# Neighbourhood attention, the delta gates and all ten convolution tiles in one stage with the rest of the second projection, on single buffers and two projection banks

## The chip, the cores and the metric

The kernel runs on one core of a Trainium2 chip. The metric is device microseconds, from launch to end; less is better. A core has five engines that run side by side, each through its own list of instructions in order: TensorE (PE, matmuls and transposes; its weight loads show as PEld), VectorE (DVE), ScalarE (ACT), GpSimd (POOL) and SyncE (SP, which issues DMA transfers; ACT issues some too). They wait for each other on semaphores. TensorE writes into PSUM, 8 banks of 512 float32 per partition; the other data lives in SBUF.

## What is computed

Two blocks of a network on 1024 tokens of width 1024, all in float32: a first block of two layers, then one layer of a second block. The change lies in that last layer. Cut to what matters:

```python
h  = _rmsnorm(x, w['norm_w']) * (1.0 + scale[:, None]) + shift[:, None]       # 1024 tokens
hc = _rmsnorm(ctx, w['norm_w']) * (1.0 + scale_c) + shift_c                   # 256 context tokens
na_q, na_k, na_v, na_z, dn_qkv, dn_z, dn_b, dn_a, g_na, g_dn = _split_proj(h @ w['w_in'])
q = _rmsnorm(_heads(na_q, NA_HEADS), w['na_q_norm']) * NA_HEAD_DIM ** -0.5    # 8 heads of 64
k = _rmsnorm(_heads(na_k, NA_HEADS), w['na_k_norm'])
# neighbourhood attention: a query row of the 16 x 64 grid sees 8 grid rows plus all context keys
s_win = jnp.einsum('bqhd,bywhd->bhqyw', q_r, k_band) + bias[None]
s_ctx = jnp.einsum('bqhd,bchd->bhqc', q_r, kc)
pr = softmax(concatenate([s_win, s_ctx]));  o = pr @ concatenate([v_band, vc])
# delta branch, prepared: short convolution (3 taps), silu, l2norm of q and k, rope, gates
qkv = silu(_short_conv(qkv_raw, w['conv_w']));  q, k, v = split(qkv)
q, k = _rope_2d(_l2norm(q)), _rope_2d(_l2norm(k));  beta = sigmoid(b_raw);  g = -exp(A_log) * softplus(a_raw + dt)
# then the gated delta rule in both directions, and the merge of the two branches
```

## The kernel before

The program is a row of stages, each ended by a barrier of all engines. A stage holds one or more parts; each part is a Python generator per engine, which emits instructions and yields a due time. `together` merges the generators of a stage by due time, start + step x the number that was yielded: that merge alone fixes the order of every engine's list. A part's unit of time is a slot, one tile of the projection.

Five parts matter here.

- **The rest of the projection** (`Project` "proj2_rest"): 10 groups of 304 columns by 8 token tiles, 80 tiles. A tile is 24 matmuls (8 contraction tiles by three products of high and low parts, line 363). ACT splits off the high part of each weight group (L398), DVE the low part (L375), ACT copies each finished PSUM bank out (L409) and stores it (L417). A matmul tile may start when the copy of the tile `banks` earlier is done; before, banks = 4.
- **NaPrepare** (lines 1520 to 1600): normalises queries and keys of 10 token tiles on DVE, transposes them on PE (L1575), and stores them to `na_t` in DRAM.
- **DeltaGates**: a few small DVE and ACT operations on 160 columns.
- **DeltaPrepare** and **DeltaPrepareLate**: the convolution, silu, norm and rope of 10 token tiles in 3 parts, 30 units. The first class does the convolution in 5 DVE operations (L1930 to L1935), the second in 3 on DVE and 2 on POOL (L2026, L2029).
- **NaAttention** (class at lines 1603 to 1793): 64 steps, 4 pairs of heads by 8 query tiles by 2 heads. A step: scores on PE for both heads of a tile at once (L1677), bias added and row maximum on DVE (`biases`, L1724, L1725, L1730, L1731), exponentials on ACT (L1773), 6 or 7 transposes (L1702), copies to `wt` by ACT (L1787) and DVE (L1750), 6 or 7 value matmuls (L1690; each shows as two records), output scaled by DVE (`output`, L1740). Each pair of heads loads queries, keys, values and a bias table `bt`; POOL makes the edge table `b5` from it (L1659).

Before, there are two stages: first the projection's rest with the gates, 6 convolution tiles and NaPrepare, then, behind a barrier, the attention with 4 convolution tiles. In the second stage every load has two buffers, and the attention uses all 8 banks: 4 for scores, 2 for transposes, 2 for values.

## Time and profile before

| | |
|---|---|
| median of 3 runs | 3998.38 us (3995.93 to 4013.67) |
| profiled execution | 4015.34 us |
| its span, first to last instruction | 4013.5 us |
| PE busy | 3264.7 us, 81% |
| PEld busy | 2702.9 us, 67% |
| DVE busy | 2146.4 us, 53% |
| ACT busy | 1316.2 us, 33% |
| POOL busy | 528.5 us, 13% |

The busy shares of the page, in 40 equal slices of 100.3 us; each digit is tenths of a slice. The two stages lie in slices 25 to 32 (2459 to 3149 us).

```profile
PE   8999977649799999355588997988768698888599
DVE  3455548868335554697654112674668444444353
PEclk9999987769899999555798998999788789989799
```

How to read such rows: a group names line, engine, operation, output<-inputs, shape and count; then busy us, mean ns of one; then how long the engine had stood idle before them and which work released it. "granted clock" is the share of TensorE's full clock (2.4 GHz) that it was given, the low level being one half.

### The profile page before, as it was taken

The numbers are of one execution on the slowest core, as the hardware profiler recorded it, in microseconds if no ns is written. First come the engines' busy times: TensorE is split into PE (matmuls) and PEld (weight loads), VectorE is DVE, ScalarE is ACT, GpSimd is POOL, SyncE is SP. The second block draws the span as 40 slices with busy tenths as digits, with TensorE's granted clock in tenths as the row PEclk, the third lists the DMA queues.
The fourth block names the chain that finished last, engine by engine and source line by source line (L and its number), as shares of the span: only waits on it lengthen the run. The fifth ranks groups of instructions, "written<-read, shape, count | busy, mean of one in ns | idle before, by whom it ended". The sixth has DMA issues, their size and how long they took to land. (4 is left out here: it accounts for less than half of the span.)

```text
span 4013.5 us, 82607 instructions
## 1 busy us (share of the span) xinstructions
PE 3264.7 (81%) x36108; PEld 2702.9 (67%) x36108; DVE 2146.4 (53%) x3603; ACT 1316.2 (33%) x2374; POOL 528.5 (13%) x430
## 2 busy tenths in 40 slices
PE   8999977649799999355588997988768698888599
PEld 7988855534598888344338997987556577777244
DVE  3455548868335554697654112674668444444353
ACT  3133325524312333455223111332445222211441
POOL 0200005411010000364100000000111022211100
PEclk9999987769899999555798998999788789989799
DMA  4522222224344221321433223654321311110430
GB/s 134 174 86 74 68 78 65 74 103 126 118 145 129 76 76 36 83 55 33 154 118 117 85 85 116 200 170 142 120 90 41 102 43 46 38 43 17 178 113 32
DMA packets 270501, 379.80 MB, mean 95 GB/s; under 512 B 46389, under 2 KB 209517, under 8 KB 268792
## 3 DMA queue, kind: packets, MB, share of 16 engines
q1 hardware_dynamic: 168074, 261.54, 21.2%
q10 hardware_dynamic: 102066, 112.97, 8.1%
q8 instruction: 285, 4.67, 0.5%
q14 instruction: 76, 0.62, 0.1%
HBM read 257.46 MB, written 118.94 MB: 94 GB/s over the span
## 5 line engine op out<-in xcount | busy, mean ns | idle before, releaser
L363 PE MATMUL psum<-proj_w_low,h_high 128*128 128x344 f32 (+1 forms) x1984 | 662.0, 334 | 0.0
L363 PE MATMUL psum<-proj_w_high,h_low 128*128 128x344 f32 (+1 forms) x1984 | 654.4, 330 | 0.0
L363 PE MATMUL psum<-proj_w_high,h_high 128*128 128x344 f32 (+1 forms) x1984 | 653.3, 329 | 0.0
L363 PEld LDWEIGHTS psum<-proj_w_low,h_high 128*128 128x128 f32 x1984 | 374.3, 189 | 10.2 <-issue 4.5
L363 PEld LDWEIGHTS psum<-proj_w_high,h_high 128*128 128x128 f32 x1984 | 374.5, 189 | 6.5
L363 PEld LDWEIGHTS psum<-proj_w_high,h_low 128*128 128x128 f32 x1984 | 374.0, 188 | 4.5
L386 DVE COPY proj_y<-psum 128x344 f32<-128x344 f32 (+1 forms) x130 | 70.5, 542 | 426.2 <-PE psum L363 426.2
L363 PE MATMUL psum<-proj_rest_w_low,h_high 128*128 128x304 f32 x640 | 201.2, 314 | 40.4 <-DVE proj_rest_w_low L375 21.1
L1355 PE MATMUL psum<-w_out,merge_yt 128*128 128x512 f32 x512 | 227.4, 604 | 1.8 <-DVE merge_yt L1238 1.8
L409 ACT ACTIVATE proj_y<-psum 128x344 f32<-128x344 f32 (+1 forms) x130 | 62.3, 479 | 450.6 <-PE psum L363 437.6
L799 POOL TENSOR_TENSOR scan_d<-scan_b 128x384 f32<-128x384 f32 x112 | 124.1, 1108 | 627.1 <-DVE scan_b L640 615.9
L363 PE MATMUL psum<-proj_rest_w_high,h_low 128*128 128x304 f32 x640 | 198.4, 310 | 0.0
L1099 DVE COPY diff_wt<-psum 128x512 f32<-128x512 f32 x64 | 44.3, 692 | 287.4 <-PE psum L1045 287.4
L363 PE MATMUL psum<-proj_rest_w_high,h_high 128*128 128x304 f32 x640 | 198.0, 309 | 0.0
L1355 PEld LDWEIGHTS psum<-w_out,merge_yt 128*128 128x128 f32 x512 | 98.5, 195 | 121.4 <-issue 118.9
L1077 DVE TENSOR_REDUCE diff_nm<-psum 128x1 f32<-128x1024 f32 x128 | 156.3, 1221 | 7.0 <-PE psum L1022 6.4
L363 PEld LDWEIGHTS psum<-proj_rest_w_low,h_high 128*128 128x128 f32 x640 | 125.8, 197 | 42.5 <-DVE proj_rest_w_low L375 21.5
L1032 PEld LDWEIGHTS psum<-diff_v,diff_wt 128*128 128x128 f32 x1024 | 119.1, 191 | 49.8 <-issue 45.5
L1118 ACT ACTIVATE diff_w<-psum,diff_nm 128x1024 f32<-128x1024 f32 x128 | 141.6, 1114 | 22.0 <-DVE diff_nm L1078 17.5
L1022 PE MATMUL psum<-diff_kk,diff_q 64*128 64x512 f32 x512 | 130.1, 627 | 8.1 <-DMA diff_v<-proj 7.9
L1032 PE MATMUL psum<-diff_v,diff_wt 128*128 128x128 f32 x1024 | 131.2, 281 | 3.5 <-DVE diff_wt L1099 3.5
L2208 PE MATMUL psum<-delta_xt,delta_ym 64*64 64x32 f32 x3200 | 121.2, 220 | 12.6 <-issue 12.4
(408 smaller groups left out, 6876.5 us busy)
## 6 DMA issues: line engine op xcount, KB each, us to landing
proj_raw<-in_w_in SPq DMA_DIRECT2D x24, 1376.0 KB, 6.8
proj<-proj_y ACTq DMA_DIRECT2D x192, 172.0 KB, 1.9
delta_x<-dn_qkv SPq DMA_DIRECT2D x40, 384.0 KB, 5.2
proj<-proj_y ACTq DMA_DIRECT2D x68, 224.0 KB, 1.9
dn_prep_x<-proj SPq DMA_DIRECT2D x54, 256.0 KB, 3.5
proj_raw<-in_w_in SPq DMA_DIRECT2D x7, 1792.0 KB, 7.9
modulate_w<-in_mod_w SPq DMA_DIRECT2D x16, 768.0 KB, 4.7
merge_z<-proj SPq DMA_DIRECT2D x8, 1536.0 KB, 7.0
```

Of the source, the lines that this page charges most:

```text
L363: last = PE.matmul(self.ps[:, j % self.banks, 0:self.width], hp[:, kt, tokens], wp[:, c % 2, kt, :], start=kt == 0 and n == 0, stop=kt == ...
L386: V.tensor_copy(self.y[:, j % 4, :], self.ps[:, j % self.banks, 0:self.width]).then_inc(*self.copied[1].inc())
L409: S.activation(self.y[:, j % 4, :], self.ps[:, j % self.banks, 0:self.width], ACT.Copy).then_inc(*self.copied[0].inc())
L799: G.tensor_tensor(sides(d[:, 0], l, 0, h, 1), sides(b, l, h - 1, 3 * P + 1, 0), sides(b, l, 0, 3 * P + h, 1), ALU.subtract)
L1022: last = PE.matmul(ps[:, self.bank + 2 * cc + half, :], self.q[rows, s, t * P:(t + 1) * P], self.kk[rows, s, half * 512:(half + 1) * 512], ...
L1032: last = PE.matmul(self.out(), self.wt[:, z, j * P:(j + 1) * P], self.v[:, s, j, :], start=j == 0, stop=j == 7)
L1077: c(V.reduce_max(nm[:, z, cc:cc + 1], self.both(cc), axis=AX))
L1099: V.tensor_copy(self.wt[:, z, 512:1024], self.ps[:, self.bank + 5]).then_inc(*self.copied_v.inc())
L1118: S.activation(self.w[:, z, cc], self.both(cc), ACT.Exp, bias=self.nm[:, z, cc:cc + 1], scale=0.125, accum_out=self.sm[:, z, cc:cc + 1]).t ...
L1355: last = PE.matmul(ps[:, 4 * s + 2 + half], self.yt[:, s, j * P:(j + 1) * P], self.wo[:, j, half * 512:(half + 1) * 512], start=j == 0, st ...
L2208: return self.nc.tensor.matmul(out, left, right, start=start, stop=stop, tile_position=(64 * i, 64 * o))
```

## The change

The two stages become one. The projection's rest runs from slot 1 (80 tiles to slot 81); NaPrepare beside it from slot 1 at 0.6 slots per unit of its own time; the gates from slot 4; all 30 convolution units, now all in the form with two operations on POOL, from slot 20 at half a slot per unit of time; the attention from slot 23 at 0.9 slots per step. The projection keeps two PSUM banks, the attention six (banks 2 to 7) with the values' result in the bank that also takes transposes 5 to 7, and values, table, edge table and output have one buffer each. So a pair's table is loaded only once the biases of the pair before are done, and its values once the value matmuls of the pair before are. Steps are reordered: values of step n now follow the transposes of step n, and scores of step n+2 stand between the values of step n and the transposes of step n+1.

```diff
 class NaPrepare(Stage):
     def dve(self):
         V, c = self.nc.vector, self.k.vo.chain
+        yield -1
         V.wait_ge(*self.consts(1))
...
             if n >= NCTX:
                 S.dma_start(self.na_t[0, :, :, tok].rearrange("h p t -> p h t"), four(512)).then_inc(*stored.inc())
-        for s in range(2):
-            S.wait_ge(*self.stored[s](self.stored[s].total - 1))
 class NaAttention(Stage):
...
-        self.q, self.kk, self.v = t("q", [P, 2, T]), t("kk", [P, 2, T2]), t("v", [P, 2, NT2, P])
-        self.bt, self.b5, self.cr = t("bt", [P, 2, 2, 14, 64]), t("b5", [P, 2, 2, 10, 64]), t("cr", [P, 10])
+        self.q, self.kk, self.v = t("q", [P, 2, T]), t("kk", [P, 2, T2]), t("v", [P, NT2, P])
+        self.bt, self.b5, self.cr = t("bt", [P, 2, 14, 64]), t("b5", [P, 2, 10, 64]), t("cr", [P, 10])
-        self.wt, self.o = t("wt", [P, 2, 896]), t("o", [P, 2, NT, P])
+        self.wt, self.o = t("wt", [P, 2, 896]), t("o", [P, NT, P])
...
     def sp(self):
         for pair in range(4):
             g = pair % 2
-            yield 16 * pair - 15.75
+            yield 16 * pair - (11 if pair else 4)
+            if pair == 0:
+                for s in range(2):
+                    SP.wait_ge(*self.prepare.stored[s](self.prepare.stored[s].total - 1))
+                SP.dma_start(self.cr[:], self.a["c_rows"]).then_inc(*self.const.inc())
             if pair >= 2:
-                SP.wait_ge(*self.valued(16 * (pair - 1) - 1))
-                SP.wait_ge(*self.biased(16 * (pair - 1) - 1))
-                SP.wait_ge(*self.edged(pair - 2))
+                SP.wait_ge(*self.scored(16 * (pair - 1) - 1))
             SP.dma_start(self.q[:, g], self.na_t[0, pair, :, CTX:]).then_inc(*self.head[g].inc())
             SP.dma_start(self.kk[:, g], self.na_t[1, pair]).then_inc(*self.head[g].inc())
-            SP.dma_start(self.v[:, g, 0:NCTX], p2[1:1 + CTX, cols]...).then_inc(*self.head[g].inc())
-            SP.dma_start(self.v[:, g, NCTX:], p2[CTX + 2:CTX + 2 + T, cols]...).then_inc(*self.head[g].inc())
-            SP.dma_start(self.bt[:, g], self.bias[2 * pair:2 * pair + 2, :, 1:15, :]...).then_inc(*self.table[g].inc())
+            yield 16 * pair - (1.3 if pair else 4)
+            if pair:
+                SP.wait_ge(*self.edged(pair - 1))
+                SP.wait_ge(*self.biased(16 * pair - 1))
+            SP.dma_start(self.bt[:], self.bias[2 * pair:2 * pair + 2, :, 1:15, :]...).then_inc(*self.table.inc())
+            yield 16 * pair - (0.2 if pair else 4)
+            if pair:
+                SP.wait_ge(*self.valued(16 * pair - 1))
+            SP.dma_start(self.v[:, 0:NCTX], p2[1:1 + CTX, cols]...).then_inc(*self.value.inc())
+            SP.dma_start(self.v[:, NCTX:], p2[CTX + 2:CTX + 2 + T, cols]...).then_inc(*self.value.inc())
     def pool(self):
-            yield 16 * pair - 15.5
-            if pair >= 2:
-                G.wait_ge(*self.biased(16 * (pair - 1) - 1))
+            yield 16 * pair - (1.1 if pair else 3)
+            G.wait_ge(*self.table(pair))
+            if pair:
+                G.wait_ge(*self.biased(16 * pair - 1))
...
     def pe(self):
         def scores(n):
-            if n >= 2:
+            if n:
                 PE.wait_ge(*self.biased(n - 1))
                 PE.wait_ge(*self.context(n - 1))
...
         def values(n):
-            if n >= 2:
-                PE.wait_ge(*self.o_copied(n - 2))
-                last = PE.matmul(ps[:, 6 + z, 0:64], self.wt[...], self.v[:, g, kt, ...], ...)
+                last = PE.matmul(self.out(), self.wt[...], self.v[:, kt, ...], ...)
+        yield -1.5
         scores(0)
         for n in range(self.STEPS):
             yield n
-            if n % 2 and n + 1 < self.STEPS:
-                scores(n + 1)
             PE.wait_ge(*self.exped(n))
             if n:
                 PE.wait_ge(*self.copied_s(n - 1))
-                PE.wait_ge(*self.copied_v(n - 1))
+                PE.wait_ge(*self.o_copied(n - 1))
             for j in range(2 + self.step(n)[4]):
-                last = PE.transpose(ps[:, 4 + j // 4, ...], self.sc[...], self.ident[:])
+                last = PE.transpose(ps[:, bank + 4 + j // 4, ...], self.sc[...], self.ident[:])
             last.then_inc(*self.turned.inc())
-            if n:
-                values(n - 1)
-        yield self.STEPS
-        values(self.STEPS - 1)
+            yield n + 0.5
+            values(n)
+            if n % 2 == 0 and n + 2 < self.STEPS:
+                yield n + 0.8
+                scores(n + 2)
+    def out(self):
+        return self.ps[:, self.bank + 5, 0:64]
     def dve(self):
+        yield -1.4
         biases(0)
         for n in range(self.STEPS):
-            yield n
-            if n + 1 < self.STEPS:
-                biases(n + 1)
+            yield n + 0.15
             V.wait_ge(*self.turned(n))
...
             V.reciprocal(self.rs[:, z:z + 1], self.sm[:, z:z + 1]).then_inc(*self.inverted.inc())
-            if n:
-                output(n - 1)
-        yield self.STEPS
-        output(self.STEPS - 1)
+            if n + 1 < self.STEPS:
+                yield n + 0.2
+                biases(n + 1)
+            yield n + 0.65
+            output(n)
     def act(self):
+        yield -1.3
         exponentials(0)
         for n in range(self.STEPS):
-            yield n
-            if n + 1 < self.STEPS:
-                exponentials(n + 1)
+            yield n + 0.15
             S.wait_ge(*self.turned(n))
             S.activation(self.wt[:, n % 2, 0:512], ps[:, bank + 4], ACT.Copy).then_inc(*self.copied_s.inc())
+            if n + 1 < self.STEPS:
+                yield n + 0.22
+                exponentials(n + 1)
...
 def build(nc, args, out):
-        rest = Project(k, "proj2_rest", above, h, [late] * 10, w2, 304, p2, 3136, row2, 2, ctx=h_ctx)
+        rest = Project(k, "proj2_rest", above, h, [late] * 10, w2, 304, p2, 3136, row2, 2, ctx=h_ctx, banks=2)
         gates = DeltaGates(k, p2, dg, rest.top)
-        na = NaPrepare(k, p2, na_t, gates.top, 4)
-        together(k, (rest, 0, 1.0), (gates, 0, 1.0), (DeltaPrepare(k, "dn_prep", range(6), p2, dn, na.top), 4, 0.95), (na, 8, 2.2))
-        attention = NaAttention(k, p2, na_t, bias, o_na)
-        together(k, (attention, 0, 1.0), (DeltaPrepareLate(k, "dn_prep_late", range(6, NT2), p2, dn, attention.top), 2, 1.1))
+        prepare = DeltaPrepareLate(k, "dn_prep", range(NT2), p2, dn, gates.top)
+        na = NaPrepare(k, p2, na_t, prepare.top, 4)
+        attention = NaAttention(k, p2, na_t, bias, o_na, na, prepare.top, 2)
+        together(k, (rest, 1, 1.0), (gates, 4, 1.5), (na, 1, 0.6), (prepare, 20, 0.5), (attention, 23, 0.9))
```

PE's list, attention of the first pair of heads. L1677/L1683 are scores, L1702/L1707 transposes, L1690/L1696 values, L363 projection matmuls. Before:

```order
L1690 MATMUL psum<-na_v_25911,na_wt_25919 128x64 [waits dve_3,dve_38,act_42]
L1690 MATMUL psum<-na_v_25911,na_wt_25919 128x64 x5
L1677 MATMUL psum<-na_kk_25910,na_q_25909 128x512 [waits act_52,dve_17]
L1677 MATMUL psum<-na_kk_25910,na_q_25909 128x512
L1677 MATMUL psum<-na_kk_25910,na_q_25909 128x256 x2
L1677 MATMUL psum<-na_kk_25910,na_q_25909 128x128 x2
L1702 MATMUL psum<-ident_49,na_sc_25915 128x128 [waits dve_38,act_42,act_39]
L1702 MATMUL psum<-ident_49,na_sc_25915 128x128 x6
L1690 MATMUL psum<-na_v_25911,na_wt_25919 128x64 [waits dve_3,dve_38,act_42]
L1690 MATMUL psum<-na_v_25911,na_wt_25919 128x64 x6
```
After (the dots are the other 22 matmuls of one projection tile):

```order
L1707 MATMUL psum<-ident_49,na_sc_22308 128x128 [waits dve_68,act_42,act_39]
L1707 MATMUL psum<-ident_49,na_sc_22308 128x128 x5
L363 MATMUL psum<-proj_rest_w_low_22281,h_high_19927 128x304 [waits act_26,dve_41]
L363 MATMUL psum<-proj_rest_w_high_22279,h_high_19927 128x304
...
L1696 MATMUL psum<-na_v_22304,na_wt_22312 128x64 [waits dve_66,act_42]
L1696 MATMUL psum<-na_v_22304,na_wt_22312 128x64 x5
L1683 MATMUL psum<-na_kk_22303,na_q_22302 128x512 [waits act_52,dve_18]
L1683 MATMUL psum<-na_kk_22303,na_q_22302 128x512
L1683 MATMUL psum<-na_kk_22303,na_q_22302 128x256 x2
L1683 MATMUL psum<-na_kk_22303,na_q_22302 128x128 x2
L1707 MATMUL psum<-ident_49,na_sc_22308 128x128 [waits dve_68,act_42,act_39]
```
Before, transposes and values of the step before follow each other with nothing between; now a projection tile stands between transposes and values of the same step, or, in other steps, between the values and the next transposes. 21 of the 80 tiles stand ahead of the first scores, 59 after them; in 7 places the next transposes come with no tile since the last.

DVE's list in one step. L1734 to L1741 (before: L1724 to L1731) are `biases`, L1759/L1750 the copy to `wt`, L1750 after and L1740 before the output. Before:

```order
L1724 TENSOR_TENSOR na_sc_25915<-psum,na_b_216_25913 128x128 [waits pe_57,pe_50]
L1725 TENSOR_TENSOR na_sc_25915<-psum,na_b_216_25913 128x512
L1730 TENSOR_REDUCE na_nm_25916<-na_sc_25915 128x1 [waits act_39,act_52,dve_17]
L1731 TENSOR_SCALAR na_nm_25916<-na_nm_25916 128x1 [waits dve_order]
L1750 COPY na_wt_25919<-psum 128x384 [waits pe_32,pe_57]
L1753 RECIPROCAL na_rs_25918<-na_sm_25917 128x1 [waits dve_3]
L1740 TENSOR_SCALAR na_o_25920<-psum,na_rs_25918 128x64 [waits dve_41,pe_32]
L2040 TENSOR_TENSOR dn_prep_late_y_25923<-dn_prep_late_y_25923,dn_prep_late_tmp_25925 128x512 [waits pool_19,dve_30]
L1960 TENSOR_SCALAR dn_prep_late_rs_25927<-dn_prep_late_rs_25927 128x8 [waits act_54]
L1961 TENSOR_TENSOR dn_prep_late_y_25923<-dn_prep_late_y_25923,dn_prep_late_rs_25927 128x512 [waits dve_order]
L1724 TENSOR_TENSOR na_sc_25915<-psum,na_b_216_25913 128x128 [waits pe_57,pe_50,dve_order]
L1725 TENSOR_TENSOR na_sc_25915<-psum,na_b_216_25913 128x512
```
After:

```order
L1759 COPY na_wt_22312<-psum 128x384 [waits pe_32,pe_57]
L1762 RECIPROCAL na_rs_22311<-na_sm_22310 128x1 [waits dve_68]
L1734 TENSOR_TENSOR na_sc_22308<-psum,na_b_216_22306 128x128 [waits pe_57,pe_50]
L1735 TENSOR_TENSOR na_sc_22308<-psum,na_b_216_22306 128x512
L1740 TENSOR_REDUCE na_nm_22309<-na_sc_22308 128x1 [waits act_39,act_52,dve_18]
L1741 TENSOR_SCALAR na_nm_22309<-na_nm_22309 128x1 [waits dve_order]
L2042 TENSOR_TENSOR dn_prep_y_22291<-dn_prep_x_22289,dn_prep_w_22290 128x512 [waits dma_37,dma_12]
L375 TENSOR_TENSOR proj_rest_w_low_22281<-proj_rest_raw_22280,proj_rest_w_high_22279 128x2432 [waits act_56,dve_order]
L1750 TENSOR_SCALAR na_o_22313<-psum,na_rs_22311 128x64 [waits dve_67,pe_32]
L1959 TENSOR_TENSOR dn_prep_y_22291<-dn_prep_y_22291,dn_prep_e_22292 128x512 [waits act_5]
L2045 TENSOR_TENSOR dn_prep_y_22291<-dn_prep_y_22291,dn_prep_tmp_22293 128x512 [waits pool_20]
L1759 COPY na_wt_22312<-psum 128x384 [waits pe_32,pe_57]
```
Before, `biases(n+1)` stand ahead of the copy of step n, which waits for the transposes; now the copy stands first, and between `biases` and the next copy stand pieces of the convolution and, here, a weight split.

SP's list at a change of pair (q, kk, v, bt are the pair's loads). Before, at the third pair:

```order
L1918 DMA dn_prep_late_rp_25928<-in_c_rope 128x64 [waits dve_29]
L1644 DMA na_q_25909<-na_t 128x1024 [waits pool_20,dve_17,pe_32]
L1645 DMA na_kk_25910<-na_t 128x1280
L1646 DMA na_v_25911<-proj 128x2x128
L1647 DMA na_v_25911<-proj 128x8x128
L1648 DMA na_bt_25912<-na_bias 128x2x896
L1913 DMA dn_prep_late_x_25921<-proj 128x512 [waits dve_6]
L1913 DMA dn_prep_late_x_25921<-proj 128x512 x2
```
After, the table and values of the third pair:

```order
L1922 DMA dn_prep_x_22289<-proj 128x512 x2
L1927 DMA dn_prep_rp_22296<-in_c_rope 128x64 [waits dve_29]
L1648 DMA na_bt_22305<-na_bias 128x2x896 [waits dve_18,pool_19]
L1922 DMA dn_prep_x_22289<-proj 128x512 [waits dve_43]
L1922 DMA dn_prep_x_22289<-proj 128x512 x2
L1653 DMA na_v_22304<-proj 128x2x128 [waits pe_32]
L1654 DMA na_v_22304<-proj 128x8x128
L1927 DMA dn_prep_rp_22296<-in_c_rope 128x64 [waits dve_29]
L1922 DMA dn_prep_x_22289<-proj 128x512 [waits dve_43]
```
Before, a pair's five loads go out together, one pair ahead; now queries and keys go out alone, the table waits for the last bias of the running pair, and the values for its last value matmul.

## Rows read from the trace of the kernel before

**Rows 1.** Stretch, us; PE, PEld, DVE, ACT, POOL busy (count); clock, DMA share, GB/s.
```profile
2459.00:2804.00 345.00, 291.69 (x1992) 289.24 (x1992) 206.41 (x313) 115.88 (x219) 0.00 (x0) 0.92 0.53 171
2804.00:3149.00 345.00, 243.10 (x1568) 200.51 (x1568) 243.24 (x561) 151.87 (x320) 40.41 (x28) 0.82 0.24 81
```
**Rows 2.** Timeline at the stages' borders: start, length, engine, line, what.
```profile
2458.65 0.62 DVE L386 COPY proj_y<-psum 128x448 f32<-128x448 f32 x1 [8.98 <-PE psum L363]
2479.73 0.62 PE L363 MATMUL psum<-proj_rest_w_low,h_high 128*128 128x304 f32 x1 [21.11 <-DVE proj_rest_w_low L375]
...
2799.08 0.33 ACTq L417 DMA_DIRECT2D proj<-proj_rest_y  x1
2815.74 2.93 PE L1677 MATMUL psum<-na_kk,na_q 64*128 64x512 f32 x8 [17.15 <-DMA na_v<-proj]
...
3144.90 0.28 DVE L1740 TENSOR_SCALAR na_o<-psum,na_rs 128x64 f32<-128x64 f32 x1 [1.06 <-PE psum L1690]
3148.78 0.33 SPq L2146 DMA_DIRECT2D delta_sums<-in_c_sums  x1
```
**Rows 3.** Timeline, PE: the first and last of 49 projection matmuls in a row.
```profile
2499.30 0.30 PE L363 MATMUL psum<-proj_rest_w_low,h_high 128*128 128x304 f32 x1
...
2505.97 0.30 PE L363 MATMUL psum<-proj_rest_w_low,h_high 128*128 128x304 f32 x1
```
**Rows 4.** Timeline, PE: the attention's blocks.
```profile
2929.49 1.78 PE L1677 MATMUL psum<-na_kk,na_q 64*128 64x512 f32 x12
...
2949.12 0.96 PE L1702 MATMUL psum<-ident,na_sc 128*128 128x128 f32 x7 [0.79 <-ACT na_sc L1773]
2949.91 1.67 PE L1690 MATMUL psum<-na_v,na_wt 128*128 128x64 f32 x14
```
**Rows 5.** Timeline, DVE: outputs of step 0 and step 15.
```profile
2829.86 0.27 DVE L1740 TENSOR_SCALAR na_o<-psum,na_rs 128x64 f32<-128x64 f32 x1
2902.91 0.28 DVE L1740 TENSOR_SCALAR na_o<-psum,na_rs 128x64 f32<-128x64 f32 x1 [1.67 <-PE psum L1690]
```
**Rows 6.** Groups by line: DVE and ACT operations that stay or go.
```profile
L1750 DVE COPY na_wt<-psum 128x256 f32<-128x256 f32 (+1 forms) x64 | 31.4, 491 | 2.1 <-PE psum L1702 1.5 <-issue 0.6
L1730 DVE TENSOR_REDUCE na_nm<-na_sc 128x1 f32<-128x768 f32 (+1 forms) x64 | 65.2, 1020 | 11.2 <-DVE na_sc L1725 4.9 <-issue 2.5 <-ACT na_sc L1769 2.0
L1731 DVE TENSOR_SCALAR na_nm<-na_nm 128x1 f32<-128x1 f32 x64 | 9.8, 154 | 2.2
L1773 ACT ACTIVATE na_sc<-na_sc,na_nm 128x768 f32<-128x768 f32 (+1 forms) x64 | 63.3, 988 | 128.7 <-DVE na_nm L1731 128.7
L1934 DVE TENSOR_TENSOR dn_prep_tmp<-dn_prep_x,dn_prep_w 128x512 f32<-128x512 f32 x18 | 12.3, 685 | 0.0
L1564 DVE TENSOR_TENSOR na_prep_x<-na_prep_x,na_prep_w 128x1024 f32<-128x1024 f32 (+1 forms) x10 | 11.2, 1119 | 0.3
L375 DVE TENSOR_TENSOR proj_rest_w_low<-proj_rest_raw,proj_rest_w_high 128x2432 fp32r<-128x2432 f32 x10 | 26.9, 2689 | 14.7 <-ACT proj_rest_w_high L398 14.6
```
**Rows 7.** Timeline: the change to the third pair of heads.
```profile
2984.83 0.68 DVE L1725 TENSOR_TENSOR na_sc<-psum,na_bt 128x512 f32<-128x512 f32 x1
2990.23 0.75 SPq L1648 DMA_DIRECT2D na_bt<-na_bias  x1
3000.20 2.33 POOL L1659 TENSOR_TENSOR na_b<-na_bt,na_cr 128x1280 f32<-128x1280 f32 x1 [20.07 <-DMA na_bt<-na_bias]
3003.11 0.69 DVE L1725 TENSOR_TENSOR na_sc<-psum,na_bt 128x512 f32<-128x512 f32 x1
```
**Rows 8.** Busy time by stretch: the first projection with dense attention beside it.
```profile
200.00:560.00 360.00, 354.29 (x2294) 307.16 (x2292) 186.57 (x295) 127.44 (x225) 0.00 (x0) 1.00 0.21 69
```
**Rows 9.** Lines 2033 (DVE) and 2026 (POOL): ns min/median/max.
```profile
L2033 DVE TENSOR_TENSOR dn_prep_late_y<-dn_prep_late_x,dn_prep_late_w x12: 681/683/2192, 2833.6 to 3090.3; 128x512 f32<-128x512 f32 x12
L2026 POOL TENSOR_TENSOR dn_prep_late_tmp<-dn_prep_late_x,dn_prep_late_w x12: 1265/1269/1714, 2829.8 to 3084.7; 128x512 f32<-128x512 f32 x12
```
**Rows 10.** Waits in the second stage: who for whom, us, times, longest.
```profile
PE psum L1702 <- ACT na_wt L1787: 67.5, 31, 13.3
```

87 lines of the change are left out of this document (42 added, 45 removed).

## Prediction

> **What bounds the kernel now.** I read four views. The busy time by stretch comes first [rows 1]: the two stages that become one take 345 us each. In the first PE is busy for 292 us and DVE for 206; in the second both are busy for 243, and neither is the bound. Summed, PE is busy 535 us of 690, DVE 450, ACT 268, POOL 40. So PE alone would fill 535 us even at the clock of these two stages (granted 0.92 and 0.82 on the mean), and DVE fits beside it. The timeline at the borders comes next [rows 2]: the last copy of the projection ahead starts at 2458.65, the first matmul of the rest at 2479.73, the last store at 2799.08, the attention's first scores at 2815.74, the last output at 3144.90, and the next stage's first transfer at 3148.78. From 2458.65 to 3148.78 is 690.1 us, and that is what the change can touch. Some 21 us at the start and some 17 between the stages are PE waiting for loads. The waits say why the second stage is slow [rows 10]: PE stands before its transposes for 67.5 us until the copies to `wt` are done. It is a loop of dependent work, not a full engine. Last, the first projection is the trace's own example of a projection on two banks with an attention woven in [rows 8]: PE busy 354 of 360 us at granted clock 1.00, though DVE there is busy for only 187, 52%.
>
> **The cost of PE's work at full clock.** 49 projection matmuls in a row start 6.67 us apart from first to last [rows 3]: 0.139 us each, 3.34 a tile. An attention step has 6 or 7 transposes, 0.96 for seven, so 0.9 on the mean; 6 or 7 values, 1.67 for seven, 1.56 on the mean; and half of a score block of 1.78, 0.89 [rows 4]. That is 3.35 a step. After the change 59 tiles lie behind the first scores and 21 ahead of them (the lists in the section on the change). So per step 59 x 3.34 / 64 = 3.08 plus 3.35, 6.4 us of PE.
>
> **The change part by part.**
>
> 1. Start. The splits of the first weights still end it, behind nearly the same transfers: 21.1 us as before [rows 2].
>
> 2. Ahead of the attention: 21 tiles and all of NaPrepare. The first stage took 319.4 us from the first matmul to the last store, 80 tiles [rows 2], 3.99 a tile, and there too NaPrepare, gates and convolution stood beside. 21 x 3.99 = 84 us. DVE has in this time four operations of 11.2 each over the ten token tiles, the model being L1564, with small ones some 46 us, the gates (some 8) and weight splits of 2.7 [rows 6]: some 60 of 84, so it fits, at 72%. Bounds: 3.55 a tile (the first projection's fullness) and 5, that is 75 to 105.
>
> 3. First loads of the attention. They wait for NaPrepare's last stores and go out 2.2 slots ahead of the first scores, some 9 us of cover. The second stage's scores came 17.15 us after PE's last matmul; less the 3.9 that a border takes (3144.90 to 3148.78) that is some 13 us of loads [rows 2]. With the last store's own time 5 us stay open; from 0 to 14. Two projection tiles follow the scores and cover the table and POOL's 2.33 us.
>
> 4. The 64 steps. This is the term that decides. DVE: 206.4 + 243.2 [rows 1], less two of the convolution's multiplications that go to POOL in 18 units, 2 x 12.3 us [rows 6], makes 425. Ahead of the attention lie 46 + 8 and four splits, 11, and 0.6 for a copy of the stage before: 359 stay for 64 steps, 5.6 a step. PE has 6.4. So PE is still fuller, but DVE is at 88% of it. How far above 6.4 does a step come? The bounds are three mixes of the same kind. The first projection: 360 / 354, 1.02, so 6.5 us [rows 8]. The first stage: 3.99 against 3.34 for the tile and, by an estimate from the small transposes of 0.14 that NaPrepare adds (72, so 0.13 a tile), 1.15 [rows 2, 3]. The second: 15 steps in 73.05 us, 4.87, against 3.35 of PE, 1.45, so 9.3 [rows 4, 5]. The new list has the first stage's cover (projection tiles to run while others work) and the second's loop. The loop from transposes to transposes is: transposes 0.9, copy 0.49, bias 0.68, maximum 1.02, negation 0.15, exponentials 0.99 [rows 4, 6, 7], and, estimated like the negation, 0.15 each for reciprocal and the sum's read-out: 4.4 us (4.7 where the bias has a tail), with hand-overs some 5.1. Transposes, values and a tile are 0.9 + 1.56 + 3.34 = 5.8, so the tile covers the loop if little stands in DVE's way; a step without a tile is covered by scores only. Against it stand 3 us of convolution pieces a step on DVE, unevenly spread (0.7 to 5), and the shared bank, for which transposes wait for the output of the step before, some 0.4 us. I take the first stage's factor, 1.15, as the nearest: 7.4 a step, 474 us.
>
> 5. Changes of pair. Before, the table of pairs three and four was late too: load issued 2990.23, POOL's addition 3000.20, biases 3003.11, against the bias before at 2984.83 [rows 7]. From issue to biases is 12.9 us. Now the load may go only after the last bias of the pair, so all three changes show it: 12.9 and 0.5 for SP, less what lies between two biases anyway, 7.4 - 1: 7 us. Behind the table load SP has convolution loads, behind POOL's wait stand the taps of the convolution, and DVE waits for these; I take 8, 24 us in all; 0 to 13 each. The values' load waits for the last value matmul but has transposes and copies of the next step to hide in.
>
> 6. Two projection banks for four. ACT must copy bank n while tile n+1 and attention work run, 6 us or more. The first stage's waits of this sort are in its 3.99; I price it at nothing more, as the first projection shows no loss with two [rows 8]. With a late ACT it costs up to 0.5 us a tile.
>
> 7. Gone: one barrier, the second stage's loads (some 17 us on PE), and half-clock time: the second stage had 0.82, a full PE had 1.00 [rows 1, 8]; this is in the factor.
>
> 8. End: 3.9 us from last output to next transfer [rows 2].
>
> Sum: 21 + 84 + 5 + 474 + 24 + 4 = 612 against 690, 78 less. The profiled execution took 4015.3 (span 4013.5), so 3937 by its own measure. It lies 17 above the median of 3998.4; the difference carried to the median gives 3920.
>
> The rule that speaks against the change is of GpSimd. In the trace POOL's multiplications of 1.27 us ran beside DVE's; of 12 operations of L2033 one took 2.19 instead of 0.68 [rows 9], 1.5 us beside 24 POOL operations. For 60 that is some 4 us on DVE, nothing on PE. The Trainium skill, SBUF — State Buffer, "Who interferes with whom", says that a VectorE instruction with two SBUF inputs and a GpSimd instruction that reads SBUF hold one port exclusively, whole instructions long; by it the lengthening could strike far more often, since nearly every convolution piece has two SBUF inputs. That is a rival below.
>
> **Rivals.**
>
> - *PE stays full, as in the first projection.* For it: the same design, two banks, tiles as filler, and the clock at 1.00. Against: DVE there 52% busy, here 88% of PE's share. 6.5 a step is 58 us less, the prologue 9 less: 545 us, 145 saved, 3855.
> - *NaPrepare is late.* Ahead of the attention it now gets 1.8 slots per token tile, 7 us, where before it had 6.6. With two buffers and a chain over DVE, ACT, PE and a store, a token tile could take 10: 20 us more, 3940.
> - *DVE becomes the bound.* If each of 60 POOL operations blocks DVE for its 1.27 us, DVE gains 76 us, 359 to 435, 6.8 a step, above PE. At 1.24 over that, midway between the factors 1.02 and 1.45, 8.4 a step: 64 more, 3984. Against: one in twelve was hit in the trace.
> - *The loop is not covered; slower than before.* One mechanism: the convolution's 3 us stand inside DVE's part of the loop, 5.1 + 3 = 8.1, and in the steps where the tile stands between transposes and values, about half, it delays the output for which the next transposes wait, some 1.2 more. That is 9.3, the second stage's own factor. 64 x 1.9 = 122 more: 3920 + 122 = 4042. It decides from 7.4 + 78 / 64 = 8.6 us a step on.
> - *The change does not do what it says* I leave at nothing: the lists show the tiles between the steps.
>
> **How the numbers follow.** Forecast 0.45, its own range 3895 to 3950; full PE 0.20; late NaPrepare 0.10; DVE as the bound 0.14; uncovered loop 0.11. Within 0.5% is 3978 to 4018, about what this kernel's measurement can tell from no change. Forecast, full PE, late NaPrepare and a part (0.05) of the DVE case are faster: 0.80. The rest of the DVE case and 0.02 of the loop case are the same: 0.11. Slower: 0.09. The range 3857 to 3990 leaves out half of the full-PE case and the slower one, under 0.2.
>
> **What would show it.** One stage of some 610 us where there were 690; granted clock there 0.93 or more; outputs (`na_o`) some 7.4 us apart within a pair; PE's waits before the transposes well under the 67 us of before, with projection tiles in their place; three gaps of 8 us or so at the table's biases; DVE busy for some 425 us. It is wrong if steps are 6.6 or 8.5 apart, if the first scores come later than 120 us after the stage's begin, if the gaps at the table are over 15 us, or if the lengthened DVE operations are many.

## The result, and the profile after the change

The changed kernel takes 3988.9 us (median of 10 runs, 3972.9 to 3996.9) where the kernel before took 4005.5 beside it (10 runs, 3990.3 to 4015.8). The ratio is 0.9959, with a 95% interval of 0.9941 to 0.9978: 17 us faster, where 78 were forecast. Carried to the 3998.4 us that the prediction started from, that is 3982 instead of 3920, inside the range near its upper end.

The busy time by stretch of the changed kernel has these five rows for the one stage that was two (columns as in [rows 1]): the start, the part ahead of the attention, scores to first output, first to last output, the end.

```profile
2447.30:2469.30 22.00, 0.00 (x0) 0.00 (x0) 3.30 (x3) 2.23 (x1) 0.00 (x0) 0.55 0.71 258
2469.30:2560.90 91.60, 82.27 (x578) 81.03 (x578) 63.20 (x79) 28.79 (x56) 1.73 (x1) 0.96 0.65 196
2560.90:2582.70 21.80, 14.96 (x76) 13.47 (x77) 11.07 (x19) 5.62 (x13) 7.37 (x5) 0.77 0.43 136
2582.70:3110.10 527.40, 436.68 (x2910) 392.57 (x2910) 358.99 (x736) 231.53 (x468) 78.61 (x58) 0.90 0.33 108
3110.10:3116.70 6.60, 0.00 (x0) 0.00 (x0) 0.88 (x2) 0.42 (x1) 0.00 (x0) 0.62 0.44 143
sum 669.40, PE 533.91 PEld 487.07 DVE 437.44 ACT 268.58 POOL 87.71; mean PE 106.78 PEld 97.41 DVE 87.49 ACT 53.72 POOL 17.54
```

The borders come from the timeline, as in [rows 2]: last copy of the stage before, first matmul of the rest, first scores, first output, last output, first transfer of the next stage.

```profile
2447.27 0.62 DVE L386 COPY proj_y<-psum 128x448 f32<-128x448 f32 x1 [8.98 <-PE psum L363]
2469.34 0.62 PE L363 MATMUL psum<-proj_rest_w_low,h_high 128*128 128x304 f32 x1 [22.11 <-DVE proj_rest_w_low L375]
2560.89 0.70 PE L1683 MATMUL psum<-na_kk,na_q 64*128 64x512 f32 x2 [2.43 <-DMA na_kk<-na_t]
2582.70 0.28 DVE L1750 TENSOR_SCALAR na_o<-psum,na_rs 128x64 f32<-128x64 f32 x1
3110.11 0.28 DVE L1750 TENSOR_SCALAR na_o<-psum,na_rs 128x64 f32<-128x64 f32 x1 [4.12 <-PE psum L1696]
3116.65 0.33 SPq L2155 DMA_DIRECT2D delta_sums<-in_c_sums  x1
```

The stage takes 669.4 us; the two took 690.1 [rows 1, 2]. That is 20.7 of the 30 us between the two profiled executions; the rest lies ahead of the stage, where the two programs are the same (it begins at 2447.27 instead of 2458.65), and is scatter. Here PE is busy 534 us, as before (535). What should have gone is time in which PE stands, and most of it is still there, in the long row: 527.4 us for 63 steps, 8.37 each, with PE idle for 90.7 of them and a granted clock of 0.90. DVE is busy 359 us, 5.7 a step where 5.6 were budgeted, and that is only 68% of the stretch. So no engine is full. The waits of that stretch say who stands before what (total us, times, longest; the arrow points from the work that ended the wait):

```profile
PE psum L1696 <- DVE na_wt L1759: 38.1, 15, 6.5
PE psum L1707 <- DVE na_o L1750: 26.7, 19, 4.7
PE psum L1696 <- ACT na_wt L1792: 19.3, 21, 2.5
PE psum L1696 <- DMA na_v<-proj: 6.3, 3, 3.6
DVE dn_prep_y L2042 <- DMA dn_qkv<-dn_prep_y: 28.5, 19, 3.3
```

The 67.5 us before the transposes [rows 10] have turned into 63.7 before the values (L1696), which now need the copies of their own transposes at once, and 26.7 before the transposes (L1707), which share a bank with the output. DVE itself stands 28.5 us before convolutions whose buffer is still being stored. Nearly all of this stands where nothing is written between. Counted in the timeline, at 36 places values follow transposes directly and cost 61.6 us, at 14 places transposes follow values directly and cost 22.5; where a tile stands between transposes and values PE waited at 3 places, for 2.2 us.

The longest wait, on the timeline (start, length, engine, line):

```profile
2699.28 0.28 DVE L1750 TENSOR_SCALAR na_o<-psum,na_rs 128x64 f32<-128x64 f32 x1
2699.47 2.68 DVE L375 TENSOR_TENSOR proj_rest_w_low<-proj_rest_raw,proj_rest_w_high 128x2432 fp32r<-128x2432 f32 x1
2702.07 0.69 DVE L1959 TENSOR_TENSOR dn_prep_y<-dn_prep_y,dn_prep_e 128x512 f32<-128x512 f32 x1
2702.79 2.70 DVE L1963 TENSOR_TENSOR dn_prep_e<-dn_prep_y 128x512 f32<-128x512 f32 x1
2705.53 0.69 DVE L1964 TENSOR_REDUCE dn_prep_ss<-dn_prep_e 128x8 f32<-128x512 f32 x1
2706.25 0.17 DVE L1965 TENSOR_SCALAR dn_prep_ss<-dn_prep_ss 128x8 f32<-128x8 f32 x1
2706.33 0.68 DVE L2045 TENSOR_TENSOR dn_prep_y<-dn_prep_y,dn_prep_tmp 128x512 f32<-128x512 f32 x1
2706.93 0.42 DVE L1759 COPY na_wt<-psum 128x256 f32<-128x256 f32 x1
...
2700.14 0.87 PE L1707 MATMUL psum<-ident,na_sc 128*128 128x128 f32 x6
2707.50 2.79 PE L1696 MATMUL psum<-na_v,na_wt 128*128 128x64 f32 x12 [6.48 <-DVE na_wt L1759]
...
2702.17 2.78 POOL L1665 TENSOR_TENSOR na_b<-na_bt,na_cr 128x1280 f32<-128x1280 f32 x1 [5.91 <-DMA na_bt<-na_bias]
```

and the busy time of the stretch in which the values run (columns as in [rows 1]):

```profile
2707.50:2710.30 2.80, 2.80 (x13) 2.80 (x14) 2.23 (x4) 1.08 (x3) 0.86 (x1) 0.50 0.02 6
```

PE's transposes end at 2701.0. Their copy (L1759, 0.42 us) begins at 2706.93, since a weight split and five convolution pieces stand ahead of it in DVE's row. PE, with no tile written there, does nothing for 6.48 us. The values after it take 2.79 us where twelve of them are otherwise 1.4 or so [rows 4]: the granted clock of these 2.8 us is 0.50, after 1.00 in the 6 us before the wait. The rows show a third thing: L1963 took 2.70 us, and POOL's addition L1665 ran from 2702.17 to 2704.95 beside it.

### The profile page after: what moved, and what is told of

Its sections match the earlier page's. It is cut to its first block and busy times, and to the rows that moved or that the text cites. A ratio compares the mean times of both kernels' runs of the same rounds, so it can differ in the third digit from the quotient of the medians.

```text
span 3983.5 us, 82620 instructions
## 1 busy us (share of the span) xinstructions
PE 3262.9 (82%) x36108; PEld 2700.3 (68%) x36108; DVE 2132.8 (54%) x3567; ACT 1317.8 (33%) x2374; POOL 570.9 (14%) x466
## 5 line engine op out<-in xcount | busy, mean ns | idle before, releaser
L363 PE MATMUL psum<-proj_w_low,h_high 128*128 128x344 f32 (+1 forms) x1984 | 661.7, 334 | 0.0
L363 PE MATMUL psum<-proj_w_high,h_low 128*128 128x344 f32 (+1 forms) x1984 | 653.6, 329 | 0.0
L363 PE MATMUL psum<-proj_w_high,h_high 128*128 128x344 f32 (+1 forms) x1984 | 652.5, 329 | 0.0
L363 PEld LDWEIGHTS psum<-proj_w_low,h_high 128*128 128x128 f32 x1984 | 373.7, 188 | 10.2 <-issue 4.5
L363 PEld LDWEIGHTS psum<-proj_w_high,h_high 128*128 128x128 f32 x1984 | 374.1, 189 | 6.6
L363 PEld LDWEIGHTS psum<-proj_w_high,h_low 128*128 128x128 f32 x1984 | 373.3, 188 | 4.5
L363 PE MATMUL psum<-proj_rest_w_low,h_high 128*128 128x304 f32 x640 | 210.9, 330 | 28.2 <-DVE proj_rest_w_low L375 22.1
L363 PE MATMUL psum<-proj_rest_w_high,h_high 128*128 128x304 f32 x640 | 202.2, 316 | 0.0
L363 PE MATMUL psum<-proj_rest_w_high,h_low 128*128 128x304 f32 x640 | 201.6, 315 | 0.0
L1696 PE MATMUL psum<-na_v,na_wt 128*128 128x64 f32 x832 | 113.9, 293 | 64.5 <-DVE na_wt L1759 38.1
L1696 PEld LDWEIGHTS psum<-na_v,na_wt 128*128 128x128 f32 x832 | 108.5, 208 | 73.4 <-issue 39.2
L363 PEld LDWEIGHTS psum<-proj_rest_w_low,h_high 128*128 128x128 f32 x640 | 130.4, 204 | 31.2 <-DVE proj_rest_w_low L375 22.5
L2035 POOL TENSOR_TENSOR dn_prep_tmp<-dn_prep_x,dn_prep_w 128x512 f32<-128x512 f32 x30 | 39.6, 1321 | 689.9 <-DMA dn_prep_x<-proj 515.3
```

The source lines that it names most:

```text
L363: last = PE.matmul(self.ps[:, j % self.banks, 0:self.width], hp[:, kt, tokens], wp[:, c % 2, kt, :], start=kt == 0 and n == 0, stop=kt == ...
L1696: last = PE.matmul(self.out(), self.wt[:, z, j * P:(j + 1) * P], self.v[:, kt, 64 * h:64 * h + 64], start=j == 0, stop=j == len(keys) - 1)
```

## The experiments

There are two theories for the 8.37 us a step. **Theory A**: PE stands because of its own written order, values right behind their transposes. **Theory B**: the copies and outputs come late because convolution pieces and splits stand ahead of them in DVE's row. Where no interval is given, a kernel ran once. Rows and steps come from one profiled execution each. That of e5 is 27 us under its kernel's median; its time outside the steps is 3424 us where e8 and e9 have 3452 and 3451, so the luck lies there and not in its steps. In all that follows a step is the time from first to last output by 63. The rows shown for each are busy time by stretch over just that time, with the columns of [rows 1].

### Projection tiles in four pieces (e1)

```diff
             for kt in range(KT):
+                if kt and kt % (KT // self.pieces) == 0:
+                    yield j + kt / KT
                 for n, (hp, wp) in enumerate(parts):
...
-        rest = Project(... banks=2)
+        rest = Project(... banks=2, pieces=4)
```

> Each projection tile of the merged stage is written in four pieces of 12 matmuls... of 6 matmuls per 0.25 slot, 24 in all as before, so that a piece of some 0.85 us comes to stand between most transposes and values and between values and the next transposes. Theory A (PE stands because values are written right behind transposes: in the changed kernel 37 such places cost 62 us and 13 places of transposes right behind values 22, while places with a tile between cost 3): the 527 us from first to last output fall by 50 or more, steps 7.5 us or less, the kernel some 50 us faster than the changed one (about 3935). Theory B (the copies to wt are late because convolution pieces and weight splits stand ahead of them in DVE's row, whatever PE has between): PE only waits elsewhere, steps 8.1 or more, kernel within 15 us of the changed one.

Measured: 3941.6 us, ratio 0.9871 (0.9847 to 0.9896).

```profile
2584.00:3076.90 492.90, 423.19 (x2906) 375.69 (x2905) 356.01 (x737) 231.85 (x468) 77.66 (x58) 0.94 0.36 116
```

Steps of 7.82, between the two. PE's idle time falls from 90.7 to 69.7 and its busy time from 436.7 to 423.2, with the same matmuls, as the clock rises from 0.90 to 0.94. Theory A holds for some 35 of the 527 us, less than the 50 that were asked for. PE still waits: in the timeline all 63 places between transposes and values now have a piece, and the values wait behind it for 41.3 us in all, the transposes behind theirs for 25.3. What they wait for comes later than a piece covers.

### All copies to wt on ACT (e2), and both edits (e5)

```diff
-            V.wait_ge(*self.turned(n))
-            if n >= 2:
-                V.wait_ge(*self.valued(n - 2))
-            V.tensor_copy(self.wt[:, z, 512:nk], ps[:, bank + 5, 0:nk - 512]).then_inc(*self.copied_v.inc())
+            V.wait_ge(*self.exped(n))
...
-            S.activation(self.wt[:, n % 2, 0:512], ps[:, bank + 4], ACT.Copy).then_inc(*self.copied_s.inc())
+            S.activation(self.wt[:, n % 2, 0:nk], ps[:, bank + 4:bank + 6].rearrange("p b c -> p (b c)")[:, 0:nk], ACT.Copy).then_inc(*self.copied_s.inc())
```

> The copy of the fifth to seventh transposed tile to wt goes from DVE to ACT, in one operation with the first four (0.60 us grows to about 0.9). Nothing of the values' inputs is then behind DVE's convolution pieces. Theory B (DVE's row delays the copies): PE's wait before values on DVE, 38 us, goes, that on ACT grows by some 10; steps about 7.9, the kernel 25 us faster than the changed one. Theory A (PE's order): the hand-over itself, about 1.3 us at each place where values follow transposes, stays and gets 0.3 longer; kernel within 10 us of the changed one.

> Both edits together: projection tiles in four pieces, and all of the copy to wt on ACT. Alone they gave 0.9871 and 0.9883 of the kernel before. If they take away different waits (places without a tile; copies behind DVE's pieces), steps go from 7.82 to about 7.45 and the kernel to about 3918 (0.980). If they take away the same waits (the gap between transposes and values), together they give little more than one: steps 7.7, 3935.

Measured: e2 3948.4 us, 0.9883 (0.9861 to 0.9905), steps 7.95; e5 3933.5 us, 0.9824 (0.9779 to 0.9869), steps 7.63.

```profile
2590.20:3091.10 500.90, 417.08 (x2910) 378.86 (x2910) 328.10 (x673) 245.56 (x468) 80.62 (x58) 0.94 0.36 114
...
2579.10:3059.60 480.50, 415.71 (x2898) 371.49 (x2895) 329.98 (x674) 246.82 (x468) 81.09 (x58) 0.94 0.37 119
```

Theory B holds as well, and for nearly as much: the copy moved off DVE's row takes 26.5 us out of the steps. The edit does three things at once: the copy no longer stands behind convolution pieces, DVE has 31 us less to do (328.1 against 359.0), and DVE no longer waits for the transposes. The run does not part them. Together they take 47 where 34.5 and 26.5 make 61, so they share a part. The kernel's ratio agrees but is too coarse to say how large that part is.

### The convolution in a stage of its own (e3)

```diff
-        together(k, (rest, 1, 1.0), (gates, 4, 1.5), (na, 1, 0.6), (prepare, 20, 0.5), (attention, 23, 0.9))
+        together(k, (rest, 1, 1.0), (gates, 4, 1.5), (na, 1, 0.6), (attention, 23, 0.9))
+        together(k, (prepare, 0, 1.0))
```

> The convolution tiles are taken out of the merged stage and put in a stage of their own behind it; only the steps are read, the whole is slower. Theory B: without convolution pieces on DVE the copies come at once, steps fall from 8.37 to 7.2 or less. Theory A: the 37 bare places still cost 1.2 us each, some 45 of 62, so steps stay at 7.8 or above. Should steps be 7.0 with the longest waits gone, the long waits (up to 6.5 us) were the convolution's. If the first tiles ahead of the attention shorten too, the convolution was in their way as well.

```profile
2576.80:3009.30 432.50, 393.55 (x2910) 358.75 (x2910) 182.60 (x415) 156.61 (x314) 8.68 (x3) 0.99 0.19 62
```

and of its waits in this stretch:

```profile
PE psum L1696 <- ACT na_wt L1792: 24.5, 34, 0.7
PE psum L1707 <- DVE na_o L1750: 8.9, 14, 1.6
PE psum L1696 <- DVE na_wt L1759: 1.1, 1, 1.1
```

Steps of 6.87 (the whole, 4228.6 us, is slower, as meant): the convolution beside the attention costs 1.5 us a step, 95 us in all. It left DVE's row, but ACT's and POOL's too (ACT busy 156.6 us instead of 231.5, POOL 8.7 instead of 78.6), so this run alone doesn't say in whose row it stood in the way. Of the 95, 52 are PE's idle time (90.7 to 38.9) and 43 are the same 2910 matmuls at the higher clock (436.7 to 393.6). The places without a tile still cost their hand-over, 0.7 us at most each before the values. The long waits were the convolution's.

### The changed attention alone, in two stages (e4, e6, e7)

e4 is the kernel before with its two stages, four banks for the projection and split convolution, and only the attention written as in the changed kernel. e6 gives the output two banks of its own. e7 also puts values and output one step behind the transposes again:

```diff
-        return self.ps[:, self.bank + 5, 0:64]
+        return self.ps[:, 6 + z, 0:64]
...
-            yield n + 0.5
-            values(n)
+            if n:
+                yield n + 0.5
+                values(n - 1)
```

> Two stages as in the kernel before, four projection banks, convolution split six to four; only the attention is written as in the changed kernel (values behind their own transposes, one table, one value and output buffer, output in the transposes' bank). Before, a step took 4.87 us there. If the new order and the single buffers cost by themselves (the loop transposes, copy, values, output, transposes is now serial: 0.9 + 0.5 + 1.6 + 0.3 and three or four hand-overs of 0.2 to 0.4): 5.4 to 6.0 us a step and changes of pair of some 8 us. If they cost nothing without tiles: 4.9.

> As the kernel with two stages and the changed attention alone (6.88 us a step there, 5.00 before), but the output goes to two banks of its own, so that transposes no longer wait for the output of the step before. If the shared bank is the cost (32 waits of transposes behind values, 48.5 us): steps fall to about 6.1 to 6.3. If values behind their own transposes are the cost (63 waits, 58.9 us), steps stay at 6.6 or above and the waits only shift.

> As e6, and values and output follow one step later, as in the kernel before: transposes n, values n-1. The single table, value and output buffers remain. If bank and order are all of the cost, steps within a pair are as before, about 4.9 on the mean of 63 with changes of pair some 8 us each; if the single buffers slow more than the three changes, it stays above 5.5.

The rows are of before, e4, e6 and e7, each from its own profile:

```profile
2829.90:3144.90 315.00, 233.97 (x1528) 194.99 (x1528) 236.73 (x547) 147.97 (x312) 35.66 (x26) 0.84 0.18 59
...
2812.40:3246.10 433.70, 326.25 (x1542) 251.92 (x1542) 240.68 (x552) 154.90 (x313) 36.10 (x26) 0.66 0.16 49
...
2816.30:3244.50 428.20, 328.18 (x1542) 254.47 (x1542) 241.19 (x551) 154.70 (x313) 36.10 (x26) 0.66 0.16 50
...
2819.50:3201.70 382.20, 300.49 (x1528) 248.33 (x1528) 239.12 (x548) 154.14 (x311) 36.09 (x26) 0.68 0.18 56
```

Steps of 5.00 before, then 6.88, 6.80 and 6.07. Written anew, the attention alone is 118.7 us longer, and e4 as a whole takes 4098.9 us against 3998.6 for the kernel before (e6 4102.2, e7 4056.7 against 4006.1). That is more than both expectations allowed. The shared bank is 0.08 of the 1.88 us in this stage, where no tile fills PE and the values' own order holds it longer. The order of values is 0.73. Of the 1.07 that stay in e7 the changes of pair, where the single buffers bite, are no part: outputs there stand 7.6, 7.1 and 6.1 us apart against 5.1, 15.8 and 6.2 before. The wait that remains in e7 is this one:

```profile
PE psum L1709 <- ACT na_sc L1791: 75.8, 34, 6.5
```

Transposes wait for exponentials. In e7, as in the changed kernel, DVE and ACT still do the bias, maximum and exponentials of step n+1 behind the copies of step n; before they did them ahead. The scores, too, stand elsewhere in PE's list than before. That these orders are the missing 1.07 is argued from this wait and was not run. And much of the loss is clock: 26.4 us of e4's 118.7 are idle time of PE, 92 are nearly the same matmuls at 0.66 instead of 0.84 (the median transpose and value matmul took 273 and 275 ns before, 421 ns both in e4).

### Shorter pieces (e8) and placed pieces (e9)

e8 cuts the weight splits on DVE and ACT in four and issues the convolution's stores earlier. e9 lets each convolution piece stand only behind a step's maximum or behind its output:

```diff
+def placed(program):
+    for t in program:
+        n = (t - 23) / 0.9
...
+        yield 23 + 0.9 * min((m + f for m in (int(n) - 1, int(n), int(n) + 1) for f in (0.3, 0.7)), key=lambda x: abs(x - n))
```

> On top of both edits, what blocks DVE and ACT in one piece is cut: the weight splits (2.68 us on DVE, 2.22 on ACT) in four pieces each, spread over the slots, and the convolution's stores go out 0.35 slot earlier, since DVE waited 28 to 33 us in 20 places for them. If DVE's row is what is left (waits for copies and outputs), steps fall by another 0.3, the kernel 20 us below e5. If only the number of hand-overs counts, same as e5 within 5 us.

> On top of e5. DVE does the same convolution pieces, but each is written either right behind a step's bias and maximum or right behind its output, never between transposes and the reciprocal's place; the normalising piece of 2.1 us or more is cut in three. If the place of the convolution in DVE's row is what makes steps 7.63 instead of the 6.87 seen without convolution: steps 7.2 or less, the kernel 25 us below e5, granted clock over 0.95. If it is the amount (DVE's 5.2 us a step and the loop behind it), steps stay within 0.15 of 7.63.

Measured: e8 3929.8 us, 0.9808 (0.9766 to 0.9850), steps 7.76, 0.13 above e5's: no gain that can be told, though DVE's wait for the convolution's stores fell from 33.5 to 15.2 us. e9 3919.1 us, 0.981 (0.976 to 0.986), steps 7.45, 0.17 below e5's: at the border of "within 0.15". Neither the length of single pieces nor their place is the main thing.

### The convolution's pace (e10 to e18)

All these are e5 with other numbers for the convolution in the call of `together`: the slot at which it starts, and the step, of which a unit takes four. Half an attention step is 0.45 slots. e15 has the convolution in a stage of its own, as e3. The diff is cut to the changed argument.

```diff
-(prepare, 20, 0.5)
+(prepare, 8, 0.6)      # e10; e11 with e9's placing
+(prepare, 14, 0.55)    # e12
+(prepare, 20, 0.6)     # e13
+(prepare, 20, 1.0)     # e14
+(prepare, 11, 0.6)     # e16
+(prepare, 20.45, 0.6)  # e17
+(prepare, 20, 0.575)   # e18
```

> On top of e5. The convolution's units begin at slot 8 instead of 20 and follow each other at 2.4 slots instead of 2, so that some 5 of 30 lie ahead of the attention and each step gets a sixth less. If amount counts: steps fall by 0.15 to 0.3 (some 15 us over 64) and the part ahead of the attention, where DVE is busy 64.5 of 93 us, grows by less than 5: 10 us below e5. If not: same or slower by the longer head.

> Both, e9 and e10. If place and amount act by themselves, the sum of the two gains, some 35 us below e5; if they are the same waits, that of the better of the two.

> On top of e5, the convolution begins at slot 14 with 2.2 slots a unit, between e5 (20, 2.0) and e10 (8, 2.4). In e10 the part ahead of the attention grew by 32 us, as DVE was full there (19.4 of 20 us), and the 64 steps fell by 48. If the two trade smoothly, here the head grows by about 10 and the steps fall by about 30: 5 to 10 us below e10, ratio about 0.974. If not, the kernel lies between e5 and e10.

> On top of e5, the convolution begins at slot 20 as there, but a unit takes 2.4 slots instead of 2.0, as in e10; it runs on behind the attention, so only the steps are read. If e10's fall from 7.63 to 6.86 came from the smaller amount per step, steps are 6.9 to 7.1 here. If it came from how e10's start places the pieces between the steps, 7.3 or more.

> As e13 with 4 slots a unit: half of e5's convolution per step. If the amount on DVE decides smoothly: halfway between e5 and a stage without it (e15), some 7.1. If only a nearly full stage suffers, no more than 0.15 above e15. Only the steps are read.

> e5 with the convolution in a stage of its own behind: no convolution beside the steps. The changed kernel without convolution had 6.87; with projection tiles in pieces and the copies on ACT PE's 38.8 us of gaps should nearly go: 6.3 to 6.5 a step, the 6.4 that the prediction had worked out for a full PE. Above 6.7 something other than the places without a tile and the convolution holds PE. Only the steps are read.

> On top of e5: the convolution at 2.4 slots a unit as in e10 and e13, begun at slot 11 instead of 8, to keep e10's short steps (6.86) with less of its longer head (32 us). If head and steps are apart, the head is some 20 us longer than e5's and the steps stay at 6.9: about 10 us below e10, ratio 0.974. If the pieces' places matter as in e12 (7.55), it is above e10.

> As e13 (6.89 a step), but all convolution pieces half an attention step later. Amount and pace are the same. If places between the steps decide, the steps differ from e13 by 0.3 or more; if amount or pace decides, by less than 0.1.

> As e13 with 2.3 slots a unit instead of 2.4: a pace between e13 (6.89) and e12 (2.2 slots, 7.55), with one unit more in the steps than e13. If there is a pace above which the steps lengthen smoothly: 7.1 to 7.3. If e12 was one unlucky placing: 6.95.

The rows, each of its own profile, are e15 (none), e14 (4 slots a unit), e13 (2.4), e18 (2.3) and e12 (2.2); e5 (2.0) is above.

```profile
2571.80:2970.00 398.20, 388.00 (x2905) 355.29 (x2905) 161.88 (x350) 172.08 (x314) 9.51 (x3) 1.00 0.20 67
...
2581.70:2990.00 408.30, 390.96 (x2906) 356.30 (x2905) 240.97 (x504) 208.20 (x391) 42.76 (x31) 0.99 0.32 106
...
2584.30:3018.60 434.30, 401.19 (x2906) 364.48 (x2906) 292.80 (x610) 233.22 (x442) 70.89 (x50) 0.97 0.39 124
...
2581.80:3034.80 453.00, 408.06 (x2891) 371.06 (x2892) 308.35 (x627) 234.91 (x443) 72.65 (x52) 0.95 0.37 121
...
2593.90:3069.80 475.90, 410.97 (x2888) 371.81 (x2886) 317.68 (x652) 238.07 (x450) 79.14 (x54) 0.94 0.35 113
```

| slots a unit | DVE busy, us | its share | PE idle, us | clock | step, us |
|---|---|---|---|---|---|
| none (e15) | 161.9 | 41% | 10.2 | 1.00 | 6.32 |
| 4 (e14) | 241.0 | 59% | 17.3 | 0.99 | 6.48 |
| 2.4 (e13) | 292.8 | 67% | 33.1 | 0.97 | 6.89 |
| 2.3 (e18) | 308.4 | 68% | 44.9 | 0.95 | 7.19 |
| 2.2 (e12) | 317.7 | 67% | 64.9 | 0.94 | 7.55 |
| 2.0 (e5) | 330.0 | 69% | 64.8 | 0.94 | 7.63 |

Without convolution a step is 6.32 us with PE full. Half of the convolution costs 0.16 more, just over the 0.15 that e14's second case allowed. From there to 2.2 slots the step grows the more steeply the more DVE gets, and DVE's share stays near two thirds: more work on it lengthens the stretch instead of filling it. e17 (the pieces of e13 half a step later, 6.98 against 6.89) and e18 (on the line between e13 and e12) speak for the pace and against one lucky place; that e12 is nearly as slow as e5 stays open.

But DVE's share is not the whole measure. e16, begun at slot 11 with 2.4 slots a unit, has as much on DVE as e18 and shorter steps, 6.79 against 7.19:

```profile
2608.50:3036.40 427.90, 397.88 (x2885) 361.73 (x2886) 307.97 (x627) 231.94 (x439) 69.79 (x51) 0.97 0.37 121
```

And e9, with 334.2 us on DVE (71%), has shorter steps than e5 with 330.0, 7.45 against 7.63. All five kernels with 2.4 slots a unit (e10, e11, e13, e16, e17) lie between 6.79 and 6.98. What goes with the long steps is one wait of PE, transposes before the output of the step before. Here it is in e13, e16, e18, e12 and e5:

```profile
PE psum L1709 <- DVE na_o L1752: 10.2, 5, 4.6
PE psum L1709 <- DVE na_o L1752: 8.4, 9, 2.7
PE psum L1709 <- DVE na_o L1752: 31.6, 16, 3.6
PE psum L1709 <- DVE na_o L1752: 42.0, 18, 5.6
PE psum L1709 <- DVE na_o L1752: 33.6, 18, 6.5
```

From e13 to e12 this wait grows by 31.8 us, and so does PE's idle time (33.1 to 64.9). In e5 DVE's outputs wait for PE's values only 6.1 us, so it is DVE's row that makes them late; that answers in part what e3 and e15 left open between DVE and ACT. The transposes wait for them because the output has its bank. e6 priced that bank only without tiles. What it costs in the merged stage was not run; two projection banks, four for scores and two for transposes leave none for it. And part of what fills DVE's row is standing: in e5 the convolution's own operations wait there 33.5 us for stores, 15.1 for POOL and some 31 for ACT, with the attention's behind them. e8 took 18 us out of the first of these and gained nothing.

e10 (3902.3 us, 0.9766, 0.9723 to 0.9809, steps 6.86) and e16 (3905.9 us, 0.978, 0.9756 to 0.9803, steps 6.79) turn this into time: they begin the convolution ahead of the attention. They beat both the kernel before and the changed one; the intervals of e10 and e5 still touch, so how much they gain on e5 isn't settled. The price is ahead of the attention: 160.5 us from the stage's begin to the first output in e10, where e5 has 134.5 (26 us more; the 32 in the expectations were taken to the first scores without regard to where the stage began), since DVE is full there and NaPrepare waits for it. In e16 it is 155.0 us. Two stretches of e10 and one of its waits:

```profile
2500.00:2520.00 20.00, 14.09 (x99) 13.34 (x98) 19.48 (x25) 6.12 (x15) 4.44 (x2) 0.97 0.73 229
2520.00:2540.00 20.00, 13.07 (x67) 12.58 (x67) 19.35 (x31) 8.48 (x15) 4.45 (x3) 0.69 0.58 186
...
PE psum L1579 <- DVE na_prep_x L1568: 25.6, 7, 10.1
```

e11 (3913.1 us, 0.9795, 0.9739 to 0.9851) adds nothing to e10, where the sum of two gains was one of its cases. Three expectations missed. e10's steps fell by 0.77 where 0.15 to 0.3 were expected, and its head (the part ahead of the first output) grew by 26 us where less than 5 were. e12 (3930.0 us, 0.9849, 0.9829 to 0.9868) shows that the trade between head and steps that I expected to be smooth is not, as a pace of 2.2 slots already has e5's long steps. e16 has the head and steps that it was to have, but not the 10 us below e10.

## Why the prediction was wrong, step by step

1. **Start**: 22.1 us against 21.1. Right.
2. **Ahead of the attention, with the first loads** (steps 2 and 3): 91.6 us against 84 + 5. Right; DVE was busy 63.2 us of the 60 or so worked out, and a late NaPrepare, the second rival, didn't come about.
3. **The 64 steps**, the term that decided: 549.2 us from first scores to last output against 474 + 24 with the changes of pair. Here is the miss, 51 of the 57 us by which the stage is longer than 612; the steps by themselves are some 71 over and the changes of pair some 20 under (6 below). The budgets were right: PE 6.4 a step against 388.0 / 63 = 6.2 at full clock, DVE 5.6 against 5.7. What failed is the factor of 1.15 over PE's work, "the first stage's factor, 1.15, as the nearest". Between changes of pair it was some 8.3 against 6.4, 1.30. I took it from a stage in which DVE was busy 206 of 345 us, 60% [rows 1], and applied it to one where the sum had DVE at 5.6 of 7.4, 76%. By the table a DVE at 59% costs almost nothing, and in the merged stage it doesn't get beyond 72% in any run (308.0 of 427.9 us in e16), so 76% was never to be had. The second stage, with DVE at 243 of 345, 71%, was nearer in this, and its factor was 1.45; but it has no tiles, and the measured 1.30 lies between the two. The sum for DVE itself was right because only its busy time was counted, and not when a copy or an output comes out of its row.
4. The sentence "the tile covers the loop if little stands in DVE's way" had the condition right and its truth wrong. And it held only where a tile stands. The section on the change says that in other steps the tile stands behind the values, so that values follow transposes directly, and the loop rival reckoned with about half; it was 36 of 63, those places had no term of their own in the sum, and they cost 61.6 us. The loop's own terms also add up to 4.5 us and not 4.4; that changes nothing else.
5. **The new order** had no price in the sum. e4 shows 1.88 us a step for order and buffers together, without tiles to cover it. So of the second stage's loss only the old loop went, and a longer one came.
6. **Changes of pair** (step 5): outputs stand 8.0, 10.7 and 9.8 us apart there against 8.3 elsewhere: 0 to 2.4 us each, not 8. This term was 20 us too dear and hid part of the miss, by luck. That the long step hides the table's load is an inference: the load itself was not timed against it.
7. **Two projection banks** (step 6): nearly nothing, as said. PE waited for a copy of the projection once, for 6.1 us, ahead of the first output, and in the steps not at all.
8. **The clock** (step 7): 0.90, under the 0.93 that was asked for. It costs 436.7 - 388.0 = 49 us against e15. It isn't taken for a cause by itself, since it rose in the runs in which PE stood less: 0.94, 0.97, 0.99, 1.00.
9. **End** (step 8): 6.5 us against 3.9.

**The rivals.** "DVE becomes the bound" named 8.4 a step and 3984, and those are the numbers that came; its mechanism isn't. DVE was to gain 76 us by lengthened operations, and is busy 437.4 us in the whole stage against the 425 of the sum. The group of line 2042, which answers to [rows 9], shows that most were not hit (ns min/median/max):

```profile
L2042 DVE TENSOR_TENSOR dn_prep_y<-dn_prep_x,dn_prep_w x30: 684/693/1236, 2549.3 to 3089.0; 128x512 f32<-128x512 f32 x30
```

The rule of the Trainium skill, SBUF — State Buffer, "Who interferes with whom", by which a VectorE instruction with two SBUF inputs and a GpSimd instruction that reads SBUF shut each other out for a whole instruction, agrees with one place of the trace: L1963, 2.70 us instead of 0.69, began inside the POOL addition of 2.78 and ended 0.5 us behind it. Over the stage DVE's operations that took over 1.15 times their group's median add up to some 13 us of excess, from all causes, where the rival had 76. "The loop is not covered" had the right mechanism, convolution pieces inside DVE's part of the loop and a late output, and was twice too large: it gave 9.3 a step, 1.9 over the forecast's 7.4, where 0.9 came. That the changed kernel was a little faster all the same, inside the stated range, is no credit to the sum: the mechanism that held was the one named for a slower kernel. "PE stays full" gave 6.5; only e14 and e15 reach that.

## What to carry to other kernels

When stages are laid beside each other, don't take the fuller engine's sum and a factor from a stage that looks alike: look up at what share the second engine ran in that stage, and which hand-overs its row holds. Here an engine whose row holds the short hand-overs of a loop beside bulk work held the loop up hardly at all at 59%, and stopped at 67 to 72% in every fuller run. The share alone didn't set the time: at the same 308 us of DVE a step took 6.79 or 7.19. Read the written order for places where producer and consumer stand directly behind one another. Each costs a hand-over even if all else is free, and the whole of what stands in the other engine's row if it isn't; small pieces of the filler closed such places better here than whole ones. And try a slower pace for the bulk work, begun before the tight part.

## What the runs showed of the hardware

In these runs idle time of PE went with a lower granted clock and was so paid a second time. In e4 the attention's matmuls, nearly the same as before, are busy 326.3 us at a granted clock of 0.66 where they were busy 234.0 at 0.84; in the merged stage 2905 to 2910 of them take 388.0 us at 1.00, 393.6 at 0.99, 423.2 at 0.94 and 436.7 at 0.90. With the convolution taken out, 43 of the 95 us gained were this. I hadn't expected the clock to be nearly half of what the waits cost.
